# Turning the residual stream in the second column of the memory keys, through four banks

### What does this kernel compute?

```
x = x + rmsnorm(merged @ w_mix_out, g_mix_post)        # the residual stream, called x2 here
h = rmsnorm(x, g_mem_pre)
mem_n = rmsnorm(mem, g_mem_kv)

q = (h @ w_mem_q).reshape(B, S, 4, 512)
kv = (mem_n @ w_mem_kv).reshape(B, 256, 2, 4, 512)
k, v = kv[:, :, 0], kv[:, :, 1]
s = einsum('bqhd,bkhd->bhqk', q, k) * 512 ** -0.5
o = einsum('bhqk,bkhd->bqhd', softmax(s), v)
x = x + rmsnorm(o @ w_mem_o, g_mem_post)
```

### Which lines change?

The fills of x2 stand behind the units of the second key column, in banks 2, 3, 6 and 7, and a fill waits for the split three fills before it. The first fill waits for both sums of the first key column and for x2. The third key column waits for all eight splits before its first matmul. ScalarE's and VectorE's splits, and the norm ahead of them, move with the fills. The first value column, which was written out for its turns, becomes part of the loop over the value columns on all three engines.

```diff
--- before.py
+++ after.py
@@ -938,12 +938,23 @@
             column(V_MIX + 8 * n, U_MIX + n, lhsA, nothing)

 
-        def keys_column(n):
+        def x2_job(k):
+            if k == 0:
+                pe.wait_ge(keys_sum, 2)
+                pe.wait_ge(res_done, 8)
+            t_fill(T_X2 + k, k, bufX_words, 2 * k, four)
+
+        def nothing(k):
+            pass
+
+        def keys_column(n, job):

             first = FIRST[1 - n % 2]
             for k in range(8):
                 v = V_MKV + 8 * n + k
                 pe.wait_ge(lo_done, v + 1)
+                if n == 2 and k == 0:
+                    pe.wait_ge(t_out, T_X2 + 8)
                 if n == 1 and k == 0:
                     for t in range(TT):
                         pe.wait_ge(acc_out[t], U_MKV)
@@ -963,18 +974,14 @@
                     if b == 0 and k == 7:
                         mm.then_inc(keys_filled, 1)
                 mm.then_inc(w_used, 1)
+                job(k)

         pe.wait_ge(t_out, T_MEM + 8)
         for n in range(ND):
-            keys_column(n)
-
-        def x2_job(k):
-            pe.wait_ge(res_done, 8)
-            t_fill(T_X2 + k, k, bufX_words, 2 * k)
+            keys_column(n, x2_job if n == 1 else nothing)

         pe.wait_ge(keys_sum, 2 * ND - 1)
-        column(V_MKV + 8 * ND, U_MKV, lhsB, x2_job)
-        with pe.Fori(1, ND) as n:
+        with pe.Fori(0, ND) as n:
             column(V_MKV + 8 * ND + 8 * n, U_MKV + n, lhsB, nothing)

 
@@ -1583,17 +1590,16 @@
                 hi_at(V_MKV, n, 8, k)
                 job(k)

-        for n in range(ND):
-            keys_column(n, x2_squares if n == 0 else nothing)
-
         def x2_split(k):
             if k == 0:
                 root(N_X2)
-            t_split(T_X2 + k, k, [actA[:, 0, 2 * k + j, :] for j in range(2)], G_MEM + 2 * k)
+            t_split(T_X2 + k, k, [actA[:, 0, 2 * k + j, :] for j in range(2)], G_MEM + 2 * k, banks=four)
+
+        for n in range(ND):
+            keys_column(n, (x2_squares, x2_split, nothing, nothing)[n])

         V_VAL = V_MKV + 8 * ND
-        column(V_VAL, U_MKV, 0, chunk(memv, 0), None, x2_split)
-        with act.Fori(1, ND) as n:
+        with act.Fori(0, ND) as n:
             column(V_VAL, U_MKV, n, chunk(memv, n), None, nothing)

         def mem_head(n):
@@ -2114,16 +2120,15 @@
                     lo_at(V_MKV, n, 8, k)
                 job(k)

-        for n in range(ND):
-            keys_column(n, x2_job if n == 0 else nothing)
-
         def x2_split(k):
             if k == 0:
                 norm(N_X2, 8)
-            t_split(T_X2 + k, k, *tiles(actA, 2 * k), G_MEM + 2 * k)
-
-        column(V_MKV, ND, x2_split)
-        with dve.Fori(ND + 1, 2 * ND) as n:
+            t_split(T_X2 + k, k, *tiles(actA, 2 * k), G_MEM + 2 * k, four)
+
+        for n in range(ND):
+            keys_column(n, (x2_job, x2_split, nothing, nothing)[n])
+
+        with dve.Fori(ND, 2 * ND) as n:
             column(V_MKV, n, nothing)

         def mem_head(n):
```

### What does the profiler show before the change?

How to read it: one execution, slowest core, us unless ns; L and a number is a source line. 1 busy time by engine, 2 the same in 40 slices (tenths; PEclk the granted TensorE clock), 3 DMA queues, 4 the chain that set the end, 5 groups by cost and what they waited for, 6 DMA issues and landing times.

```text
span 1770.8 us, 25290 instructions
## 1 busy us (share of the span) xinstructions
PE 1760.8 (99%) x8950; PEld 1484.5 (84%) x8950; DVE 1174.4 (66%) x1654; ACT 934.9 (53%) x1278; POOL 61.2 (3%) x128
## 2 busy tenths in 40 slices
PE   9999999999999999999999999999999999999998
PEld 7888888888888888888888888888888888888886
DVE  6555565665455655544655477777777788888887
ACT  7555555665446554444555474444444444455554
POOL 4000000000000100000000100000000000000002
PEclk9999999999999999999999999999999999999999
DMA  8456454554556655555445555555555555656565
GB/s 298 147 191 194 150 178 147 173 175 161 207 195 222 212 185 184 181 187 186 156 150 177 188 195 199 184 186 188 190 190 189 184 183 184 199 175 207 185 202 190
DMA packets 192548, 330.85 MB, mean 187 GB/s; under 512 B 17335, under 2 KB 43879, under 8 KB 191079
## 3 DMA queue, kind: packets, MB, share of 16 engines
q1 hardware_dynamic: 190934, 318.48, 54.8%
q10 hardware_dynamic: 1552, 11.54, 1.6%
HBM read 325.81 MB, written 4.19 MB: 186 GB/s over the span
## 4 chain that ended last, share of the span: by engine, by line
PE 99%; DVE 1%; ACT 0%; issue 0%; DVEq 0%; POOL 0%; POOLq 0%
PE bank L1109 18%; PE bank L617 13%; PE bank L619 13%; PE bank L618 13%; PE bank L1111 9%; PE bank L1192 4%; PE bank L1191 4%; PE bank L1190 4%; PE bank L1035 3%; PE bank L960 3%; PE bank L961 2%; PE bank L1036 2%; PE bank L823 2%; PE bank L642 1%; PE bank L824 1%; PE bank L687 1%
## 5 line engine op out<-in xcount | busy, mean ns | idle before, releaser
L1830 DVE TENSOR_TENSOR wlo<-raw,whi 128x1024 fp32r<-128x1024 f32 x520 | 636.7, 1227 | 495.1 <-ACT whi L1304 342.9
L1304 ACT ACTIVATE whi<-raw 128x1024 fp32r<-128x1024 f32 x352 | 372.5, 1059 | 425.4 <-PE bank L1111 209.6
L1109 PE MATMUL bank<-actA,whi 128*128 128x512 f32 x1344 | 472.0, 394 | 0.0
L1111 PE MATMUL bank<-actA,wlo 128*128 128x256 f32 x1344 | 380.1, 283 | 0.0
L1109 PEld LDWEIGHTS bank<-actA,whi 128*128 128x128 f32 x1344 | 252.5, 188 | 58.3
L1290 ACT ACTIVATE whi<-raw 128x1024 fp32r<-128x1024 f32 (+1 forms) x168 | 176.1, 1051 | 154.8 <-PE bank L619 70.0
L1111 PEld LDWEIGHTS bank<-actA,wlo 128*128 128x128 f32 x1344 | 252.7, 188 | 0.0
L617 PE MATMUL bank<-whi,actA 128*128 128x512 f32 x524 | 212.8, 406 | 0.1
L619 PE MATMUL bank<-whi,actA 128*128 128x512 f32 x524 | 206.8, 395 | 0.0
L618 PE MATMUL bank<-wlo,actA 128*128 128x512 f32 x524 | 206.7, 395 | 0.0
L617 PE MATMUL bank<-whi,actB 128*128 128x512 f32 x448 | 178.2, 398 | 0.1
(11 more groups left out here) (296 smaller groups left out, 2334.6 us busy)
## 6 DMA issues: line engine op xcount, KB each, us to landing
raw<-in_w_ffn_in SPq DMA_DIRECT2D x88, 1024.0 KB
raw<-in_w_in SPq DMA_DIRECT2D x46, 1024.0 KB
raw<-in_w_ffn_out SPq DMA_DIRECT2D x84, 512.0 KB, 4.6
raw<-in_w_mem_kv SPq DMA_DIRECT2D x32, 1024.0 KB
raw<-in_w_attn_br SPq DMA_DIRECT2D x16, 1024.0 KB
raw<-in_w_mix_out SPq DMA_DIRECT2D x16, 1024.0 KB
raw<-in_w_mem_q SPq DMA_DIRECT2D x16, 1024.0 KB
raw<-in_w_mem_o SPq DMA_DIRECT2D x16, 1024.0 KB
```

What stands on the lines that cost most here:

```text
L1109: pe.matmul(dst[:, :], whi[:, s, o:o + P], actA[:, :, kt, :], start=(kt == 0), stop=False)
L1111: mm = pe.matmul(dst[:, 0:S], wlo[:, s, o:o + P], actA[:, 0, kt, :], start=False, stop=(kt == KD - 1))
L1304: act.activation(whi[:, ks % AHEAD, 0:w], raw[:, c, ks % 2, 0:w], ACT.Copy).then_inc(hi_done, 1)
L1830: dve.tensor_tensor(wlo[:, vs % AHEAD, 0:w], raw[:, c, vs % 2, 0:w], f32(whi[:, vs % AHEAD, 0:w]), ALU.subtract).then_inc(lo_done, 1)
```

### How fast was the old version?

| | before |
|---|---|
| median of 3 runs | 1772.19 us (1772.08 to 1772.35) |
| profiled execution, its time | 1772.59 us |
| profiled execution, its span | 1770.8 us |
| TensorE matmul busy | 1760.8 us (99%) |
| weight loads busy (beside the matmuls) | 1484.5 us (84%) |
| VectorE busy | 1174.4 us (66%) |
| ScalarE busy | 934.9 us (53%) |
| mean granted TensorE clock | 0.999 |
| share of TensorE in the chain that ended last | 99% |

### What was expected?

The prediction took TensorE to bound the stretch, with no matmul or transpose removed. Two new waits, 0.9 + 3.6 = 4.5 us, on 1772.2 us gave 1776.7 us, range 1775.2 to 1779.0.

### Did it help?

New time over old: 1.004, so close to no change.

The changed kernel takes 1779.36 us (median of 6 runs, 1778.85 to 1780.03) against 1772.26 us for the kernel before (1771.94 to 1772.55): 7.1 us or 0.4% slower, ratio 1.004 with a 95% interval of 1.003 to 1.0051. The time lies 0.36 us above the predicted range.

The account below looks back on a forecast made before the run.

Parts of the forecast that it names:

- the turns' own time only moves: First value column to second key column: the eight turns take 2.5 us of TensorE time out and bring the same in.
- the four banks gain nothing: Second key column: turns can follow without waiting for a split, but TensorE waits for none today, so no gain.
- The first wait: Behind the second key column's first unit: TensorE is ready at 666.08, the last residual ends at 666.94, about 0.9 us.
- The long wait: End of the second key column: the third starts only when all eight turns are split, about 3.6 us lost.
- The clock: After the long wait: a lower clock would add a few us, counted only as the range's upper end.

### Why was the prediction right in direction and too low in time?

**The main cause, outright.** The change put the last turn behind the last unit of the second key column, while the third key column writes the banks that the turns use. So TensorE stood for 3.6 us until that turn was split, and behind the stop it ran for about 3.4 us at the 1.2 GHz level, which cost 1.5 us more. A third loss of 1.0 us came at the first turn, which waited for the end of x2. Together these are 6.1 of the 6.2 us by which the stretch from the first key matmul to the first query matmul (the stage) grew. With the same turns in the same column and banks, but one unit later at the start and ending two units earlier, the kernel took 1772.52 us against 1772.29 us before: by the medians all of the loss but a few tenths was in where the first and the last turn stood.

**That the turns' own time only moves: right, with a size misread.** The prediction let 2.5 us of transposes leave the first value column and enter the key column. It took the 2.5 us from two windows of the kernel before, the first of which ends 1.9 us ahead of the column's end. By the starts of the matmuls the eight turns took 2.9 us in the value column. In the kernel with the waits removed the key columns took 3.1 us more than before and the values 3.2 us less; the stage took 182.5 us, as long as before (182.6). The wrong size did no harm, because it left on one side what it added on the other.

**That the four banks gain nothing: right.** TensorE waited for no split in the value column, so there was nothing to win. The kernel that keeps the four banks and loses the waits is no faster than before (1772.52 against 1772.29 us).

**The first wait, forecast as 0.9 us: right.** It is 1.0 us by the starts of the instructions, and with this wait alone left the stage was 0.9 us longer and the kernel took 1773.68 us.

**The long wait, forecast as 3.6 us: right.** It was read from the kernel before as a chain behind the column's last matmul: copy of the keys, rounding of a weight unit, its remainder, the split of the turn. After the change the chain ran in that order, and TensorE lost 3.6 us.

**The clock: the step that failed.** The prediction named a lower clock behind the long wait, but only as the upper end of its range, and put it at nothing in the sum. No stretch of the kernel before showed TensorE idle so long with work behind it, so no row gave a price; that kernel shows 0.50 only at its very end (1768.0 to 1770.8), behind its last matmul (1762.35). The trace after shows the price: granted clock 1.00 up to about 695.1 us, 0.50 to about 698.5, then 1.00, and six matmul pairs in 3.63 us where the full clock takes 2.1. With the wait kept as long but mostly filled with twelve unused matmuls the clock stayed at 1.00, the stage became 1.6 us shorter, and the kernel took 1777.32 us instead of 1779.36. With the price in, the sum would have been 0.9 + 3.6 + 1.5 = 6.0 us, 1778.2: inside the range, and still 1.2 us under the measured time, of which the first wait has 0.1 and the rest was not settled (below).

The Trainium skill, page "TensorE: Matmul & The Clock Gate", section "What's actually happening", says that the array's clock is set to half or full by how busy the engine has lately been; the trace agrees in both levels, 0.50 and 1.00. The Trainium skill, same page, section "Terms", puts the penalty at half of the time spent at the half clock. By the windows that time is 0.88 + 1.00 + 1.00 + 0.54 = 3.4 us (a mean clock of 0.56 over 1 us is 0.88 us at 0.50), so the estimate by the Trainium skill would be 1.7 us; the starts of the matmuls give 1.5, and that stands here: these pairs take 0.35 us at the full clock and 0.64 at half, less than twice.

**What stays open.** The medians differ by 7.1 us and the stage by 6.2. In the profiled executions 0.5 us of the rest lies ahead of the key columns (first key matmul at 640.8 before, 641.3 after), and it arises in the first 16 us, where TensorE waits for the first inputs. In the six profiled kernels, whose TensorE instructions are the same up to the keys, that first key matmul lies anywhere from 640.4 to 641.6 us, and in two kernels that also have the turns in the key columns and the loop it came earlier than before (640.4 and 640.5). So the shift does not come with the moved turns as such; one execution of each can't tell the spread of executions from an effect of the program. The price of the clock may differ between executions too: of the eleven runs of the two kernels that keep the long wait bare, the four slowest (1779.64 to 1780.24 us) are the four with a mean granted clock of 0.997, the others (1778.16 to 1779.42) have 0.998. That would fit a longer slow stretch in those four, but none of them was profiled. With the range's end only 0.36 us short, this rest decided with the clock that the time fell outside it.

### What carries over to other kernels?

Before moving work of one engine to an earlier stage, look at both ends of the new place: whether its input is ready at the first piece, and whether the next stage takes over the buffers right behind the last. A piece put behind the last unit of a stage leaves its whole split chain (here 3.6 us) bare, while with the last piece two units earlier, and the first one unit later, the kernel took 1772.52 us against 1772.29. And when a forecast contains a TensorE stop like this one of 3.6 us, put a slower stretch behind it into the likeliest case, since a busy column shows nothing of it: read the clock column and the starts of the matmuls.

### What did the runs show of the hardware that was not expected?

The granted clock was still 1.00 throughout the wait of 3.6 us. It fell when TensorE was at work again, about 1.3 us behind the end of the wait in the changed kernel (693.78 to 695.1) and about 1.0 us in the kernel with the first value column written out (693.63 to 694.6), and stayed low for about 3.4 us while matmuls ran back to back. A wait of 1.0 us did not bring it, and neither did the long wait with twelve unused matmuls in it. Half the clock did not halve the pace: a pair of 512 and 256 columns went from 0.35 to 0.64 us, a factor of 1.8.
